# Layer 0's attention steps: scores first, stick-breaking scores copied out of PSUM, narrow units turned in one round

## The diff under test

Five things change in the loop. The tensor engine computes a step's scores ahead of the turning of the unit two steps back. In group B the vector engine copies the scores from ps[0] to SBUF (q_copy), the absolute value and the breaking read the copy, and the breaking of a unit stands in the next step. The exponential of the broken scores (q_soft) moves from the head of the scalar engine's step to its end, after the logarithms. The second round of turning moves behind the sample's keys. Units of 128 and 256 keys are turned with both heads in one round, and copied out by one instruction.

```diff
@@ -238,6 +238,7 @@
         tp_ab = wr0[:, 2048:4096].rearrange("p (r x) -> p r x", r=2)
         UNITS_A, UNITS_AB, STEPS_AB = 16, 32, 40
         ROT_A = 8
+        logs_done = sem("logs_done")
 
         sp_c = area(trc + 9216, 2048).rearrange("p (r x) -> p r x", r=2)
         dg_c = area(trc + 9216 + 2048, 256).rearrange("p (r x) -> p r x", r=2)
@@ -254,6 +255,14 @@
             if t < UNITS_A:
                 return AQ + c, AK, 0, c, i, t % 2, (i + 1) * P
             return BQ + c, BK + c, P + c * P, 4 + c, i, t % 2, (i + 1) * P
+
+        def heads_turned(t):
+
+            return [(0, 1)] if unit_ab(t)[4] <= 1 else [(0,), (1,)]
+
+        def rounds_to(t):
+
+            return sum(len(heads_turned(x)) for x in range(t))
 
         def uses_k0(p):
             return 4 * p - 2 if p else 0
@@ -653,25 +662,31 @@
                         pe.matmul(ps[0][:, s * 512 + i * P:s * 512 + w], C["ident"], C["strict"],
                                   start=False, stop=True).then_inc(ph["qk"], 1)
 
-            def q_turn(t, s):
+            def q_turn(t, r):
 
                 qc_, kc_, vc_, oc_, i, u, w = unit_ab(t)
-                if s == 0:
+                if r >= len(heads_turned(t)):
+                    return
+                if r == 0:
                     pe.wait_ge(ph["soft"], t + 1)
-                if 2 * t + s:
-                    pe.wait_ge(ph["turn_out"], 2 * t + s)
-                for j in range(i + 1):
-                    tile = sp_ab[:, u, s * 512 + j * P:s * 512 + (j + 1) * P]
-                    if t < UNITS_A:
-                        mm = pe.matmul(ps[1][:, j * P:(j + 1) * P], tile, dg_a[u][:, s * P:(s + 1) * P], start=True, stop=True)
-                    else:
-                        mm = pe.transpose(ps[1][:, j * P:(j + 1) * P], tile, C["ident"])
+                if t:
+                    pe.wait_ge(ph["turn_out"], rounds_to(t) + r)
+                elif r:
+                    pe.wait_ge(ph["turn_out"], r)
+                for n, s in enumerate(heads_turned(t)[r]):
+                    for j in range(i + 1):
+                        out = ps[1][:, n * w + j * P:n * w + (j + 1) * P]
+                        if t < UNITS_A:
+                            mm = pe.matmul(out, sp_ab[:, u, s * 512 + j * P:s * 512 + (j + 1) * P], dg_a[u][:, s * P:(s + 1) * P],
+                                           start=True, stop=True)
+                        else:
+                            mm = pe.transpose(out, qk[:, AQ + 2 * u + s, j * P:(j + 1) * P], C["ident"])
                 mm.then_inc(ph["turned"], 1)
 
             def q_sums(t):
 
                 qc_, kc_, vc_, oc_, i, u, w = unit_ab(t)
-                pe.wait_ge(ph["turn_out"], 2 * t + 2)
+                pe.wait_ge(ph["turn_out"], rounds_to(t + 1))
                 if t:
                     pe.wait_ge(ph["out"], t)
                 for j in range(i + 1):
@@ -772,18 +787,18 @@
 
             for t in range(STEPS_AB):
                 p, q = t // 8, t % 8
-                if 2 <= t < UNITS_AB + 2:
-                    q_turn(t - 2, 0)
                 if t < UNITS_AB:
                     q_scores(t)
                 if 2 <= t < UNITS_AB + 2:
-                    q_turn(t - 2, 1)
+                    q_turn(t - 2, 0)
                 if q == 1 and p >= 2:
                     pick(p - 2)
                 if q < 5 and p:
                     turn_a(p - 1, q)
                 if q < 5 and p < 4:
                     keys_a(p, q)
+                if 2 <= t < UNITS_AB + 2:
+                    q_turn(t - 2, 1)
                 if q < 5 and p:
                     turn_b(p - 1, q)
                 if q < 5 and p < 4:
@@ -1107,8 +1122,10 @@
             def q_abs(t):
 
                 *_, i, u, w = unit_ab(t)
-                act.wait_ge(ph["qk"], 2 * t + 2)
-                act.activation(qk[:, AQ + 2 * u:AQ + 2 * u + 2, 0:w], both(ps[0][:], w), ACT.Abs)
+                act.wait_ge(ph["read"], t + 1)
+                if t >= UNITS_A + 2:
+                    act.wait_ge(ph["turned"], rounds_to(t - 1))
+                act.activation(qk[:, AQ + 2 * u:AQ + 2 * u + 2, 0:w], both(sp_ab[:, u], w), ACT.Abs)
 
             def q_log(t):
                 *_, i, u, w = unit_ab(t)
@@ -1121,16 +1138,23 @@
             def q_soft(t):
 
                 *_, i, u, w = unit_ab(t)
-                act.wait_ge(ph["read"], t + 1)
-                z = both(sp_ab[:, u], w)
+                act.wait_ge(logs_done, t - UNITS_A + 1)
+                z = qk[:, AQ + 2 * u:AQ + 2 * u + 2, 0:w]
                 act.activation(z, z, ACT.Exp).then_inc(ph["soft"], 1)
 
-            def q_turn_out(t, s):
+            def q_turn_out(t, r):
                 *_, i, u, w = unit_ab(t)
-                act.wait_ge(ph["turned"], 2 * t + s + 1)
+                if r >= len(heads_turned(t)):
+                    return
+                act.wait_ge(ph["turned"], rounds_to(t) + r + 1)
                 if t >= 2:
                     act.wait_ge(ph["pv"], 2 * t - 2)
-                act.activation(tp_ab[:, u, s * 512:s * 512 + w], ps[1][:, 0:w], ACT.Copy).then_inc(ph["turn_out"], 1)
+                heads = heads_turned(t)[r]
+                if len(heads) == 2:
+                    act.activation(both(tp_ab[:, u], w), ps[1][:, 0:2 * w].rearrange("p (s x) -> p s x", s=2), ACT.Copy).then_inc(ph["turn_out"], 1)
+                else:
+                    at = heads[0] * 512
+                    act.activation(tp_ab[:, u, at:at + w], ps[1][:, 0:w], ACT.Copy).then_inc(ph["turn_out"], 1)
 
             def turn_a_out(p, g):
                 w = 512 if g < 4 else P
@@ -1171,22 +1195,22 @@
 
             for t in range(STEPS_AB):
                 p, q = t // 8, t % 8
-                if UNITS_A < t <= UNITS_AB:
-                    q_soft(t - 1)
                 if 2 <= t < UNITS_AB + 2:
                     q_turn_out(t - 2, 0)
                 if UNITS_A <= t < UNITS_AB:
                     q_abs(t)
+                if q < 5 and p:
+                    turn_a_out(p - 1, q)
                 if 2 <= t < UNITS_AB + 2:
                     q_turn_out(t - 2, 1)
-                if q < 5 and p:
-                    turn_a_out(p - 1, q)
                 if UNITS_A <= t < UNITS_AB:
                     q_log(t)
                 if t < UNITS_A:
                     q_exp(t)
                 if q < 5 and p < 4:
                     keys_b_out(p, q)
+                if UNITS_A < t <= UNITS_AB:
+                    q_soft(t - 1)
                 if q == 4 and p < 4:
                     sample_abs(p)
                 if q == 5 and p < 4:
@@ -1528,7 +1552,7 @@
                 *_, i, u, w = unit_ab(t)
                 dve.wait_ge(ph["qk"], 2 * t + 2)
                 if t >= 2:
-                    dve.wait_ge(ph["turned"], 2 * t - 2)
+                    dve.wait_ge(ph["turned"], rounds_to(t - 1))
                 z = both(sp_ab[:, u], w)
                 dve.tensor_tensor(z, both(ps[0][:], w), pen_p[:, OFF[i]:OFF[i] + w].unsqueeze(1).broadcast_to([P, 2, w]),
                                   ALU.add).then_inc(ph["read"], 1)
@@ -1545,10 +1569,18 @@
                     op = dve.tensor_scalar(dg_a[u][:, s * P:(s + 1) * P], C["ident"], st_p[:, u, 4 + s:5 + s], None, ALU.mult)
                 op.then_inc(ph["soft"], 1)
 
+            def q_copy(t):
+
+                *_, i, u, w = unit_ab(t)
+                dve.wait_ge(ph["qk"], 2 * t + 2)
+                if t < UNITS_A + 2:
+                    dve.wait_ge(ph["turned"], rounds_to(t - 1))
+                dve.tensor_copy(both(sp_ab[:, u], w), both(ps[0][:], w)).then_inc(ph["read"], 1)
+
             def q_break(t):
 
                 *_, i, u, w = unit_ab(t)
-                e, z = qk[:, AQ + 2 * u:AQ + 2 * u + 2, 0:w], both(ps[0][:], w)
+                e, z = qk[:, AQ + 2 * u:AQ + 2 * u + 2, 0:w], both(sp_ab[:, u], w)
                 dve.wait_ge(ph["exp"], t + 1)
                 dve.scalar_tensor_tensor(e, z, 0.0, e, ALU.max, ALU.add)
                 dve.drain()
@@ -1556,8 +1588,8 @@
                     rev = qk[:, AQ + 2 * u + s, w - 1::-1]
                     dve.tensor_tensor_scan(rev, rev, rev, 0.0, ALU.add, ALU.bypass)
                 dve.drain()
-                dve.wait_ge(ph["turned"], 2 * t - 2)
-                dve.tensor_tensor(both(sp_ab[:, u], w), z, e, ALU.subtract).then_inc(ph["read"], 1)
+                dve.tensor_tensor(e, z, e, ALU.subtract).then_inc(logs_done, 1)
+                dve.drain()
 
             def q_out(t):
                 qc_, kc_, vc_, oc_, i, u, w = unit_ab(t)
@@ -1653,6 +1685,10 @@
                     chosen(t)
                 if t < UNITS_A:
                     q_max(t)
+                if UNITS_A <= t < UNITS_AB:
+                    q_copy(t)
+                if UNITS_A < t <= UNITS_AB:
+                    q_break(t - 1)
                 if q == 0 and p >= 2:
                     weigh(p - 2)
                 if q == 1 and p >= 2:
@@ -1667,8 +1703,6 @@
                     weight(p - 1)
```

(2 more changed lines are left out.)

## The computation

```python
def dsa_attend(q, q_idx, w_idx, qpos, k, v, k_idx, kpos, n_sel):          # mixer A
    ...
    s = jnp.einsum('btgrd,btkgd->btgrk', qg, k_sel) * dh ** -0.5
    s = jnp.where(valid[:, :, None, None, :], s, -jnp.inf)
    p = jax.nn.softmax(s, axis=-1)
    o = jnp.einsum('btgrk,btkgd->btgrd', p, v_sel)
...
def stick_breaking_attend(q, qpos, k, v, kpos):                           # mixer B
    z = jnp.einsum('bthd,bshd->bhts', q.astype(f32), k.astype(f32)) * dh ** -0.5
    strict = (kpos[None, :] < qpos[:, None])[None, None]
    log_stay = jnp.where(strict, jax.nn.log_sigmoid(-z), 0.0)
    shifted = jnp.concatenate([log_stay[..., 1:], jnp.zeros_like(log_stay[..., :1])], axis=-1)
    log_pass = lax.cumsum(shifted, axis=shifted.ndim - 1, reverse=True)
    weight = jnp.where(strict, jnp.exp(jax.nn.log_sigmoid(z) + log_pass), 0.0)
    o = jnp.einsum('bhts,bshd->bthd', weight, v.astype(f32))
```

## Where the time went without the edit

| | before |
|---|---|
| time, median of 3 | 2179.78 us (2178.3 to 2184.92) |
| time of the profiled execution | 2179.58 us |
| its span | 2177.9 us |
| PE busy | 1971.5 us, 91% |
| DVE busy | 735.6 us, 34% |
| ACT busy | 421.8 us, 19% |
| granted tensor clock, mean | 0.951 |

### Profiler output for the unedited kernel

How to read it: one execution, slowest core, us unless ns; L and a number is a source line. 1 busy time by engine, 2 the same in 40 slices (tenths; PEclk the granted TensorE clock), 3 DMA queues, 4 the chain that set the end, 5 groups by cost and what they waited for, 6 DMA issues and landing times.

```text
span 2177.9 us, 32241 instructions
## 1 busy us (share of the span) xinstructions
PE 1971.5 (91%) x11246; PEld 1426.5 (65%) x11246; DVE 735.6 (34%) x1600; ACT 421.8 (19%) x766; POOL 267.5 (12%) x482
## 2 busy tenths in 40 slices
PE   7899967877778999999999899888798999999996
PEld 5467524544556777777777675455576777777774
DVE  2379875556501411110000422567504111100002
ACT  1221024454501200000000300344413000000000
POOL 3002121221120000000000000233200000000000
PEclk9999987988779999999999999999999999999998
DMA  7111083877562122212222220699611222222221
GB/s 233 57 42 49 1 344 112 315 264 253 219 223 68 58 67 67 67 58 68 67 67 67 87 66 31 236 373 362 234 58 49 68 67 67 67 68 67 67 67 53
DMA packets 95092, 264.48 MB, mean 121 GB/s; under 512 B 13649, under 2 KB 20050, under 8 KB 94354
## 3 DMA queue, kind: packets, MB, share of 16 engines
q0 software_dynamic: 46560, 167.80, 22.6%
q1 hardware_dynamic: 44146, 88.86, 11.6%
q10 hardware_dynamic: 4288, 6.51, 0.9%
HBM read 255.30 MB, written 7.82 MB: 121 GB/s over the span
## 4 chain that ended last, share of the span: by engine, by line
PE 77%; DVE 6%; DMA 5%; ACT 3%; issue 3%; DVEq 3%; ACTq 2%; SPq 1%; POOLq 0%; POOL 0%; PEldq 0%
PE ps L490 60%; PE ps L546 3%; DMA arena<-in_kv_c 3%; DMA arena<-in_kv_ab 2%; DVE arena L1325 1%; PE ps L730 1%; DMA arena<-in_lambdas 1%; DVEq L1329 1%; ACTq L333 1%; PE ps L576 1%; PE ps L706 1%; PE ps L666 1%; PE ps L716 1%; PE ps L880 1%; PE ps L647 1%
## 5 line engine op out<-in xcount | busy, mean ns | idle before, releaser
L490 PE MATMUL ps<-hs,wring 128*128 128x288 f32 x3520 | 874.8, 411 | 25.7 <-ACT hs L997 17.1
L490 PEld LDWEIGHTS ps<-hs,wring 128*128 128x128 f32 x3520 | 676.3, 193 | 221.5 <-issue 21.0
L490 PE MATMUL ps<-arena,wring 128*128 128x288 f32 x2048 | 500.4, 408 | 5.7 <-DVE arena L1359 5.7
L490 PEld LDWEIGHTS ps<-arena,wring 128*128 128x128 f32 x2048 | 391.5, 191 | 114.6 <-issue 6.6
L417 POOL DMA_DIRECT2D wring<-in_weights x170 | 90.2, 531 | 1332.3 <-PE ps L490 1332.0
L1357 DVE TENSOR_TENSOR arena<-arena,norm 128x576 f32 x64 | 48.5, 758 | 371.6 <-ACT arena L1016 365.3
L1314 DVE TENSOR_TENSOR norm<-norm 128x576 f32<-128x576 f32 x24 | 18.2, 759 | 448.6 <-ACT norm L1007 448.6
L1016 ACT ACTIVATE arena<-ps 128x576 f32 (+1 forms) x76 | 49.4, 650 | 527.3 <-PE ps L490 527.3
L1007 ACT ACTIVATE norm<-ps 128x576 f32<-128x576 f32 x32 | 20.8, 650 | 633.0 <-PE ps L490 633.0
L348 POOL DMA_DIRECT2D arena<-in_kv_ab x128 | 68.8, 538 | 312.4 <-PE ps L716 156.3
L1441 DVE TENSOR_SCALAR_CACHE_REDUCE arena<-arena,isel 128x1088 f32<-128x1088 f32 (+1 forms) x124 | 91.3, 793 | 4.9 <-issue 2.5
(11 more groups left out here) (247 smaller groups left out, 1748.5 us busy)
## 6 DMA issues: line engine op xcount, KB each, us to landing
wring<-in_weights POOLq DMA_DIRECT2D x174, 512.0 KB, 3.8
arena<-in_kv_ab SPq DMA_DIRECT2D x128, 320.0 KB, 5.4
arena<-in_kv_ab POOLq DMA_DIRECT2D x128, 320.0 KB, 6.5
arena<-in_kv_c SPq DMA_DIRECT2D x128, 256.0 KB, 5.0
arena<-in_kv_c POOLq DMA_DIRECT2D x128, 256.0 KB, 5.6
arena<-in_w_v_ab SPq DMA_DIRECT2D x1, 2592.0 KB, 27.5
xs<-in_x_t SPq DMA_DIRECT2D x4, 576.0 KB, 8.9
out_y_t<-xs SPq DMA_DIRECT2D x4, 576.0 KB, 2.8
```

Of the source, the lines that this page charges most:

```text
L490: mm = pe.matmul(out[:, h * 512:h * 512 + TH], wring[:, slot, k], inp[:, b * KD + k, h * TH:(h + 1) * TH], start=(b == 0 and k == 0), stop ...
```

## Expected

It took the scores' 28.5 us wait for the breaking to bound layer 0's stick-breaking steps. Half of it (14) plus 5 for copy waits less 6 of new waits gave 2179.8 - 13, about 2167 us, between 2153 and 2178 us.

## On the chip

Faster: a run takes 1.4% less time than it did.

The changed kernel took 2152.06 us (median of 4, 2148.38 to 2154.31) against 2181.61 us for the kernel before (median of 4). The ratio is 0.9863 with a 95% interval of 0.984 to 0.9886: 29.6 us faster. A later repeat of the same kernel gave 2154.85 us against 2179.03 us, 24.2 us faster, ratio 0.9886 (0.9861 to 0.991). So the gain is 24 to 30 us, where 13 us had been forecast.

A forecast was written before the change was run, and what follows sets the result against it.

The forecast's parts named there:

- the scores' wait for the vector engine's breaking: Layer 0, sixteen stick-breaking steps: next scores wait for the breaking in the same PSUM bank, 28.5 us in 12 pieces.
- only half of that wait would pay: Steps 5 to 7 of each eight: the vector engine's queue sets the pace, so about 14 of 28.5 us count.
- fewer waits on the copies of turned tiles: Tensor engine's waits for scalar engine copies, 17.4 and 6.5 us: single rounds and a later second round save about 5.
- 6 us of new waits: New waits ahead of the turning, some 3 us for each of the two sample pairs, set against the gain.
- 14 + 5 - 6 = 13: Whole kernel: half the breaking wait plus fewer copy waits, less new waits, gives 13 us off 2179.8 us.
- Its way to a slower kernel: Later exponential and extra copies hold the turning over 2 us in sixteen steps: about 2187 us; slower by over 0.3%: 0.09.

## Afterwards

### Why the prediction fell short

The forecast was 13 us less; measured were 29.6 us, and 24.2 us in a repeat. Main cause: the change freed the tensor engine of waits, and each wait had two prices, its idle time and slower work at half clock around it. In the loop of layer 0, which ran in 330.7 us instead of 357.3 us, idle time fell by 10.4 us and what the clock took, (1 - granted clock) x length by stretch, fell by 15.9 us. The busy time of the same instructions fell by 16.2 us, which bears it out. The prediction priced the idle time and left out the clock.

- It named as the bound of the stick-breaking steps the scores' wait for the vector engine's breaking, 28.5 us. Right: the wait is gone from the changed kernel. With only the copy, the later breaking and the scores ahead of the turning in these steps, steps 17 to 32 took 142.6 us, against 156.9 us before and 143.4 us with the whole change.
- It said that only half of that wait would pay, because in steps 5 to 7 of each eight the vector engine is full with the sample's scans. Right in direction: steps 19 and 20 went from 26.6 to 15.8 us, while in steps 21 to 24 the value sums waited 3.33 us for an output copy behind the sample's scans and the turning 2.69 us for the late exponential.
- It counted 5 us for fewer waits on the copies of turned tiles. These waits fell from 23.9 to 9.5 us, by 14.4 us, so the term was too small. With every unit turned in two rounds again the kernel kept 15.3 us of its gain; with the copy undone and the single rounds kept it was 16.5 us faster than before.
- It set 6 us of new waits against that, too few: the wait for the exponential is 10.2 us, the one for the output copy grew from 7.1 to 14.9 us, the sample's turning waits 10.0 instead of 3.7 us, and group A's scores wait 4.1 us for the instruction that reads the scores before them, 28.4 us in sum. It had 19 us of waits gone (14 and 5), and 42.9 us went. So both sides of the sum were some 23 us too small and nearly cancel, which is luck: forecast was a net 13 us of idle time, measured are 10.4 us.
- The step that failed is the sum "14 + 5 - 6 = 13", which turns waits into time one to one and puts the clock at nothing; measured are some 16 us in the loop. Shown by experiment for steps 17 to 32: in the kernel before, 98 filler matmuls (matmuls whose results nothing reads) in the waits, with every dependence kept, made it 11.6 us faster; the granted clock of these steps rose from 0.87 to 0.98 and they took 149.2 us instead of 156.9 us. For the rest of the loop (9.8 of the 15.9 us) the clock's part is read from the profile and not tested by itself.
- Its way to a slower kernel, 2187 us by new waits of over 2 us in each of sixteen steps, did not come: the new waits are 28.4 us, 1.8 us a step, and besides the 28.5 us another 14.4 us of waits went. Over 2 us in sixteen steps against 28.5 us gives 2183 us and more; 2187 us takes 2.2 us a step.

The trace before had said so. Its granted clock was 0.87 in those steps and 0.74 in steps 19 and 20. Three transposes took 0.55 us ahead of a 3.67 us wait, and three took 0.85 us behind it:

```profile
461.26 0.55 PE L668 MATMUL ps<-cst,wring 128*128 128x128 f32 x3
465.48 0.80 PE L647 MATMUL ps<-arena 64*128 64x128 f32 x4 [3.67 <-DVE wring L1560]
...
467.22 0.85 PE L668 MATMUL ps<-cst,wring 128*128 128x128 f32 x3
```

The Trainium skill, in "TensorE: Matmul & The Clock Gate", section "HAM oscillation — how this bites in real kernels", says that waits between bursts of matmuls let the clock fall, so that the next burst starts cold, and prices it at half of the throttled time. The trace agrees. What the clock took in steps 17 to 32, an estimate of 20.4 us (0.13 x 156.9), fell to 3.0 us (0.02 x 149.2) with the waits filled, and the kernel's own instructions there took 14.6 us less busy time; the kernel kept 7.7 us of it, since the filler takes time itself.

Open: how far the parts overlap. By the times of the whole kernel the change without the copy and the copy alone add up (16.5 + 12.3 against 24.2 to 29.6 us). By the loop's length they overlap (20.4 + 16.9 against 26.6 us), mostly in steps 17 to 32, where the change without the copy was still 6.5 us faster than before. The loop is the steadier measure, since much of the scatter lies behind it, but it rests on one profile of each kernel.

### What to carry to other kernels

Before pricing a wait of the tensor engine, read the granted clock of the stretch. Where it is below 1, taking the wait away can give its idle time and part of (1 - clock) x length; in this loop the second was 1.5 times the first. Filler matmuls in a wait are a cheap test of it, since they leave the dependences as they are. Where one unit's long chain holds a PSUM bank, as here, look for a copy that frees it: a copy of 1.2 us took 14.3 us off steps 17 to 32, but only 3.3 us where the scores still stood behind the turning. So place the work that it frees ahead of what now comes late, and count the steps in which the copying engine is already full apart.

### What the runs showed that was not expected

Work added to a kernel made it faster: with 98 filler matmuls in the waits of the kernel before, 196 more tensor instructions (11442 against 11246), it took 11.6 us less. Steps 17 to 32 then ran at a granted clock of 0.98, though 17.7 us of idle time stayed in them (149.2 us, of which 131.5 us busy).

A lower clock is not always paid for. In the kernel that has only the copy with what it needs, steps 0 to 8 are the code of the kernel before; they ran at a granted clock of 0.72 instead of 0.76 and took 86.6 us both times. The tensor engine was busy 1.0 us longer and idle 1.0 us less (55.4 and 31.2 us against 54.4 and 32.2 us). So (1 - clock) x length, 3.4 us more there, is an upper bound of what a lower clock costs.
